# A two-block transformer kernel on one core: tokens and result with channels on partitions, instead of transposes at both ends

## What was changed

The host joins the meta tokens and the tokens and hands them over as one array, channels on partitions, in the layout of `hT`; the gain of the first norm comes in its own small array in the same way. The device loads four pairs of chunks straight into `hT`, between the halves of the first weight panels. The transposes of the tokens, of the gain, the copies of DVE and the matmuls on zeros between them go; the run of zeros ahead grows from 9 to 11 calls. At the end the transposes, the copies of ACT and `outT` go, and SP stores from `hT` in four stores; the host turns the result.

```diff
         @block.sync
         def _(sp):
-            sp.dma_start(c1[:, 0:P], a["c1"][:, 0:P]).then_inc(sem["ident_in"], 16)
-            x_rows = a["x"].rearrange("b (j p) d -> p (b j) d", p=P)
-            sp.dma_start(xin[:, :, 0:D // 2], x_rows[:, :, 0:D // 2]).then_inc(sem["x_in0"], 16)
-            sp.dma_start(xin[:, :, D // 2:D], x_rows[:, :, D // 2:D]).then_inc(sem["x_in1"], 16)
+            def tokens_in(pair):
+                two = slice(2 * pair, 2 * pair + 2)
+                sp.dma_start(hT[:, two, :], a["tokens"][:, two, :]).then_inc(sem[f"x_in{pair}"], 16)
+
+            tokens_in(0)
...
                 if l == 0:
-                    for s in range(2):
-                        load(sp, 0, s, whole(w_in, 0, DC, s * PANEL))
+                    first, second = whole(w_in, 0, DC, 0)
+                    load(sp, 0, 0, [first])
+                    for pair in (1, 2):
+                        tokens_in(pair)
+                    sp.wait_ge(sem["wlo"], 2)
+                    sp.dma_start(stage[:, 0, 4:8, :], second[2]).then_inc(panel_in[1], 16)
+                    tokens_in(3)
+                    sp.dma_start(c1[:, 0:P], a["c1"][:, 0:P]).then_inc(sem["ident_in"], 16)
+                    load(sp, 0, 1, whole(w_in, 0, DC, PANEL))
                     parameter_rows()
...
-            for ready, c0, c1_ in ((2, 0, 4), (3, 4, 6), (5, 6, 8)):
-                cols = slice(c0 * P, c1_ * P)
-                sp.wait_ge(sem["out_ready"], ready)
-                sp.dma_start(out[:, cols].rearrange("(j p) d -> p j d", p=P), outT[:, :, cols]).then_inc(sem["stored"], 16)
-            sp.wait_ge(sem["stored"], 3 * 16)
+            def store(c0, n, rnd):
+                for c in range(c0, c0 + n):
+                    sp.wait_ge(lin_read[c % 4], rnd)
+                sp.dma_start(out[:, c0:c0 + n, :], hT[:, c0:c0 + n, META:T]).then_inc(sem["stored"], 16)
+
+            store(0, 4, R_ALL - 1)
+            store(4, 2, R_ALL)
+            store(6, 1, R_ALL)
+            store(7, 1, R_ALL)
+            sp.wait_ge(sem["stored"], 4 * 16)
...
-            warm(9)
-            pe.wait_ge(sem["ident_in"], 16)
-            pe.wait_ge(sem["x_in0"], 32)
-            for c in range(DC):
-                if c == 1:
-                    pe.wait_ge(sem["gain_in"], 16)
-                    nc.tensor.transpose(aux[3][:, 0:DC], grow[:, :], ident[0:DC, 0:DC]).then_inc(sem["gain_turned"], 1)
-                if c >= 4:
-                    pe.wait_ge(sem["h0"], c - 3)
-                if c == DC // 2:
-                    pe.wait_ge(sem["x_in1"], 16)
-                cols = slice(c * P, c * P + P)
-                nc.tensor.transpose(lin[c % 4][:, 0:META], metain[:, cols], ident[0:META, 0:META])
-                for j in range(2):
-                    t = nc.tensor.transpose(lin[c % 4][:, META + j * P:META + (j + 1) * P], xin[:, j, cols], ident)
-                t.then_inc(sem["turned"], 1)
-                if c > 1:
-                    warm(1)
+            warm(11)
...
                 for p in range(5):
                     down(1, p, (0, 1))
-                    if p == 1:
-                        for j in range(2):
-                            for c in range(4):
-                                pe.wait_ge(lin_read[c], R_ALL - 1)
-                                t = nc.tensor.transpose(aux[j][:, c * P:(c + 1) * P], final(c, j), ident)
-                            t.then_inc(sem["turned_back"], 1)
-                    if p == 3:
-                        turned_back(aux[2], 4)
-                        turned_back(aux[2], 5).then_inc(sem["turned_back"], 1)
                 down(1, 5, (0,))
                 down(1, 5, (1,))
-                turned_back(aux[3], 6).then_inc(sem["turned_back"], 1)
-                turned_back(lin[0], 7).then_inc(sem["turned_back"], 1)
...
             for pair in range(DC // 2):
-                act.wait_ge(sem["h0"], 2 * pair + 2)
+                act.wait_ge(sem[f"x_in{pair}"], 16)
                 raw_hi(xH, slice(0, T), 0, gain0, 0, 2 * pair)
-                if pair in (1, 2):
-                    split_hi(act, 0, 0, [pair - 1])
+                if pair in (0, 2):
+                    split_hi(act, 0, 0, [pair // 2])
...
-            for c in range(DC):
-                dve.wait_ge(sem["turned"], c + 1)
-                v.tensor_copy(hT[:, c, :], lin[c % 4][:, 0:T]).then_inc(sem["h0"], 1)
-                if c % 2 and c > 2:
-                    dve.wait_ge(sem["h0"], c - 1)
-                    raw_lo(xL, xH, slice(0, T), c // 2, gain0, 0, c - 3)
-            split_lo(dve, 0, 0)
-            dve.wait_ge(sem["h0"], DC)
-            raw_lo(xL, xH, slice(0, T), DC // 2, gain0, 0, DC - 2)
+            dve.wait_ge(sem["gain_in"], 16)
+            for pair in range(DC // 2):
+                if pair == 3:
+                    split_lo(dve, 0, 0)
+                dve.wait_ge(sem[f"x_in{pair}"], 16)
+                raw_lo(xL, xH, slice(0, T), pair + 1, gain0, 0, 2 * pair)
             split_lo(dve, 0, 1)
...
     given = {name: _np.ascontiguousarray(inputs[name]) for name in INPUTS}
+    tokens = _np.concatenate([given.pop("meta_tokens"), given.pop("x")[0]])
+    given["tokens"] = _np.ascontiguousarray(tokens.T.reshape(DC, P, T).transpose(1, 0, 2))
+    given["first_gain"] = _np.ascontiguousarray(given["norm_mix"][0].reshape(DC, P).T)
...
-    out = nc.dram_tensor("out", (1, SEQ, D), _mybir.dt.float32, kind="ExternalOutput").ap()
-    build(nc, a, tables["places"], out.rearrange("b t d -> (b t) d"))
+    out = nc.dram_tensor("out", (DC, P, SEQ), _mybir.dt.float32, kind="ExternalOutput").ap()
+    build(nc, a, tables["places"], out.rearrange("c p t -> p c t"))
     r = _run(nc, [arrays], core_ids=[0])
-    return r.results[0]["out"]
+    return _np.ascontiguousarray(r.results[0]["out"].reshape(1, D, SEQ).transpose(0, 2, 1))
```

More of the change, by code:

```diff
@@ L241, in build @@
         sem = {name: ctx.enter_context(nc.semaphore(name)) for name in PER if name not in ("panel_in", "lin_read")}
-        for name in ("ident_in", "gain_in", "x_in0", "x_in1", "ones_in", "gain_turned", "gain_read", "tables_in", "h0", "rows", "zeroed", "blank", "scratch", "rows2_0", "rows2_1", "par_in", "stored", "turned", "turned_back", "out_ready", "cleared", "pe_stood", "dve_stood", *SECOND):
+        for name in ("ident_in", "gain_in", "x_in0", "x_in1", "x_in2", "x_in3", "ones_in", "tables_in", "rows", "zeroed", "blank", "scratch", "rows2_0", "rows2_1", "par_in", "stored", "turned", "cleared", "pe_stood", "dve_stood", *SECOND):
             sem[name] = ctx.enter_context(nc.semaphore(name))
@@ L405, in build @@
         assert f_at <= x_at
[L407 to L411, removed]
+        rows, s_at = tile("rows", [P, 2 * DEPTH, 2, P], arena + 12 * D)
         gain0, _ = tile("gain0", [P, DC], y_at + 3 * 1024)
@@ L933, in warm @@
                     mm(aux[2][:, 0:P], zero[:, 0, :], zero[:, 1, :])
-            warm(9)
-            pe.wait_ge(sem["ident_in"], 16)
-            pe.wait_ge(sem["x_in0"], 32)
-            for c in range(DC):
-                if c == 1:
-                    pe.wait_ge(sem["gain_in"], 16)
-                    nc.tensor.transpose(aux[3][:, 0:DC], grow[:, :], ident[0:DC, 0:DC]).then_inc(sem["gain_turned"], 1)
-                if c >= 4:
-                    pe.wait_ge(sem["h0"], c - 3)
-                if c == DC // 2:
-                    pe.wait_ge(sem["x_in1"], 16)
-                cols = slice(c * P, c * P + P)
-                nc.tensor.transpose(lin[c % 4][:, 0:META], metain[:, cols], ident[0:META, 0:META])
-                for j in range(2):
-                    t = nc.tensor.transpose(lin[c % 4][:, META + j * P:META + (j + 1) * P], xin[:, j, cols], ident)
-                t.then_inc(sem["turned"], 1)
-                if c > 1:
-                    warm(1)
+            warm(11)
             def parameters():
+                pe.wait_ge(sem["ident_in"], 16)
                 pe.wait_ge(sem["rows"], 12 * 16)
@@ L977, in layer @@
                 if l == 0:
-                    pe.wait_ge(sem["h0"], DC - 2)
                     multiply_raw(pe, 0, None, halves(0, xH, xL), T, 0)
@@ L1311, in first_pair @@
                 multiply(pe, m, 1, r, halves(1, hi, xL2), SEQ, behind_first=True)
[L1313 to L1318, removed]
-                for j in range(2):
-                    t = nc.tensor.transpose(b[:, (2 * j + c % 2) * P:(2 * j + c % 2 + 1) * P], final(c, j), ident)
-                return t
             def mlp2(name, which, m, r):
@@ L1490, in _ @@
             EXP_LN, SILU = "natural_log_exp_and_others", "silu_and_others"
-            act.dma_start(metain[:, :], a["meta_tokens"]).then_inc(sem["x_in0"], 16)
-            act.dma_start(grow[:, :], a["norm_mix"][0].rearrange("(c p) -> c p", p=P)).then_inc(sem["gain_in"], 16)
+            act.dma_start(gain0[:, :], a["first_gain"]).then_inc(sem["gain_in"], 16)
             act.dma_start(c1[:, P:early], a["c1"][:, P:early]).then_inc(sem["ones_in"], 16)
@@ L1508, in raw_hi @@
```

(24 more changed lines are left out.)

## The computation

```python
def rms_norm(x, g):
    xf = x.astype(jnp.float32)
    y = xf * lax.rsqrt(jnp.mean(xf * xf, axis=-1, keepdims=True) + EPS)
    return (y * g.astype(jnp.float32)).astype(x.dtype)

def first_block(x, meta_tokens, norm_mix, w_in, ...):
    meta = jnp.broadcast_to(meta_tokens.astype(x.dtype)[None], (Bsz, N_META, x.shape[2]))
    h = jnp.concatenate([meta, x], axis=1)
    for l in range(DEPTH):
        n = rms_norm(h, norm_mix[l])
        h = h + hybrid_mixer(n, w_in[l], ...)
        n = rms_norm(h, norm_ffn[l])
        h = h + conv_gated_mlp(n, w_up[l], conv_ffn[l], w_down[l])
    return h[:, N_META:]

def reference(x, meta_tokens, ...):
    x = first_block(x, meta_tokens, ...)
    return second_block(x, ...)      # two more layers of mixer and MLP
```

## Where the time went without the edit

| what | value |
|---|---|
| time, median of 3 runs | 1581.89 us (1580.0 to 1582.49) |
| time of the profiled execution | 1582.13 us |
| its span | 1580.3 us |
| granted TensorE clock, mean | 0.998 |
| PE busy | 1568.6 us, 99% of the span |
| DVE busy | 1162.4 us, 74% |
| ACT busy | 888.7 us, 56% |
| POOL busy | 64.1 us, 4% |
| DMA moved | 262.79 MB, mean 166 GB/s |

### Its profile

The page is one execution under the profiler, slowest core; times in us unless marked ns, Lnnn a source line. Parts: engine busy times, 40 slices in busy tenths (PEclk is TensorE's granted clock), DMA queues, the critical chain, the costliest instruction groups (busy, mean ns, idle before and its releaser), DMA issues.

```text
span 1580.3 us, 34673 instructions
## 1 busy us (share of the span) xinstructions
PE 1568.6 (99%) x12667; PEld 1535.6 (97%) x12667; DVE 1162.4 (74%) x1920; ACT 888.7 (56%) x1396; POOL 64.1 (4%) x60
## 2 busy tenths in 40 slices
PE   9999999999999999999999999999999999999999
PEld 8989899999999998899999999999999999999999
DVE  7879877766569698777665668888756757688863
ACT  5565656555455665665554565666545456466653
POOL 3101001000000110010000000000010000100000
PEclk9999999999999999999999999999999999999999
DMA  6744254655646542457666546466565545656563
GB/s 197 218 150 121 68 160 148 199 169 170 184 142 180 154 138 81 134 161 219 197 189 187 176 137 182 152 200 185 181 186 184 167 136 161 190 156 200 183 189 120
DMA packets 274545, 262.79 MB, mean 166 GB/s; under 512 B 20537, under 2 KB 272869, under 8 KB 274451
## 3 DMA queue, kind: packets, MB, share of 16 engines
q1 hardware_dynamic: 272883, 257.49, 52.8%
q0 software_dynamic: 1376, 3.87, 0.9%
q10 hardware_dynamic: 192, 0.14, 0.0%
HBM read 256.70 MB, written 3.43 MB: 165 GB/s over the span
## 4 chain that ended last, share of the span: by engine, by line
PE 88%; DVE 8%; issue 2%; ACT 2%; DMA 0%; DVEq 0%; ACTq 0%
PE lin L557 24%; PE lin L560 24%; PE lin L565 23%; PE aux L923 6%; PE lin L923 3%; PE lin L611 3%; DVE wL L544 2%; PE lin L644 1%; PE lin L582 1%; DVE nT L2582 1%; DVE nL L2587 1%; PE aux L560 1%; PE aux L557 0%; PE aux L565 0%; DVE ML L2225 0%
## 5 line engine op out<-in xcount | busy, mean ns | idle before, releaser
L535 ACT ACTIVATE wH<-stage 128x1024 fp32r<-128x1024 f32 x488 | 493.5, 1049 | 459.5 <-PE lin L560 318.0
L544 DVE TENSOR_TENSOR wL<-stage,wH 128x1024 fp32r<-128x1024 f32 x488 | 571.8, 1215 | 127.5 <-PE lin L565 67.7
L557 PE MATMUL lin<-nH,wH 128*128 128x256 f32 (+2 forms) x2256 | 558.1, 286 | 0.8 <-DVE u L2631 0.6
L560 PE MATMUL lin<-nL,wH 128*128 128x256 f32 (+2 forms) x2256 | 553.3, 284 | 0.0
L557 PEld LDWEIGHTS lin<-nH,wH 128*128 128x128 f32 x2256 | 424.4, 188 | 4.2 <-issue 2.2
L560 PEld LDWEIGHTS lin<-nL,wH 128*128 128x128 f32 x2256 | 425.5, 189 | 0.9 <-issue 0.7
L565 PE MATMUL lin<-nH,wL 128*128 128x256 f32 (+2 forms) x2256 | 294.9, 283 | 0.0
L565 PEld LDWEIGHTS lin<-nH,wL 128*128 128x128 f32 x2256 | 281.5, 188 | 0.0
L557 PE MATMUL lin<-aH,wH 128*128 128x256 f32 (+1 forms) x704 | 172.4, 284 | 0.0
L560 PE MATMUL lin<-aL,wH 128*128 128x256 f32 (+1 forms) x704 | 172.2, 284 | 0.0
L560 PEld LDWEIGHTS lin<-aL,wH 128*128 128x128 f32 x704 | 132.8, 189 | 0.0
(11 more groups left out here) (421 smaller groups left out, 2151.5 us busy)
## 6 DMA issues: line engine op xcount, KB each, us to landing
stage<-in_w_up SPq DMA_DIRECT2D x88, 512.0 KB, 4.7
stage<-in_ffn_w_up SPq DMA_DIRECT2D x88, 512.0 KB, 4.5
stage<-in_w_in SPq DMA_DIRECT2D x52, 512.0 KB, 4.7
stage<-in_w_down SPq DMA_DIRECT2D x40, 512.0 KB, 3.7
stage<-in_ffn_w_down SPq DMA_DIRECT2D x40, 512.0 KB, 4.4
stage<-in_w_gate SPq DMA_DIRECT2D x32, 512.0 KB, 4.6
stage<-in_even_w_in SPq DMA_DIRECT2D x24, 512.0 KB, 4.6
stage<-in_w_out SPq DMA_DIRECT2D x16, 512.0 KB, 4.0
```

What stands on the lines that cost most here:

```text
L535: nc.scalar.activation(wH[:, s, ks, 0:n], stage[:, s, ks, 0:n], ACT.Copy).then_inc(sem["whi"], 1)
L544: nc.vector.tensor_tensor(wL[:, s, ks, 0:n], stage[:, s, ks, 0:n], wH[:, s, ks, 0:n].bitcast(F32), ALU.subtract).then_inc(sem["wlo"], 1)
L557: mm = nc.tensor.matmul(banks[b][0:rows_, 0:width], wH[:, s, k, cols], xh, start=start and n == 0, stop=False)
L560: mm = nc.tensor.matmul(banks[b][0:rows_, 0:width], wH[:, s, k, cols], xl, start=False, stop=False)
```

## Expected

The prediction took PE to bound the kernel almost everywhere, so only its two ends mattered. It summed 5.5 + 1.4 + 0.9 = 7.8 us, from 1581.89 to 1574.1 us, with a range from 1571.0 to 1577.5 us.

## Timing with the edit

The edit hardly moved the run time (-0.36%).

In six runs each, the changed kernel took 1574.97 us (1573.12 to 1576.94) and the kernel before 1581.43 us (1578.83 to 1582.5): a ratio of 0.9964, 95% interval 0.9952 to 0.9976. The gain is 6.5 us between the medians. The profiled execution of the changed kernel took 1575.3 us with a span of 1573.5 us and a mean granted clock of 0.999; against the span of 1580.3 us before, that is 6.8 us.

What follows compares the result with a forecast made beforehand.

Steps and rivals of the forecast that it cites:

- 5.5 us at the start: Start of the kernel: the mean square moves from 22.21 to about 16.7 us, 5.5 us gained.
- 1.4 us for the transposes at the end: End, between the last products: four transposes cost 0.48 us of PE, so removing twelve gains 1.4 us.
- 0.9 us behind the last addition: End: the last store no longer waits from 1576.89 to 1577.83 for a transpose and copy, 0.9 us gained.
- That PE's ends alone matter, and where the squares would start: Whole kernel: PE bounds it almost everywhere, so only its ends matter; at the start, squares begin at 10.6 instead of 16.06.
- That the 5.5 us gained up to the mean square would stay, with the parameter rows landed around 15 us and no gaps of PE behind: Start, behind the mean square: rows land around 15 us, in time, and PE runs without gaps, so the 5.5 us stays.
- That the mean square's 22.21 us was the kernel's own start: Start of the kernel before: the profile's 22.21 us for the mean square was the base of the 5.5 us gain.
- The end: Last products and stores: 1.4 us from twelve transposes and 0.9 us behind the last addition; the store itself stays.
- The way to the slower side: Start: half-clock products, late parameter rows and second panel cost over 7.8 us, about 1584 us; slower by over 0.2%: chance 0.02.

## Afterwards

### Why the prediction was right in its time and wrong in part of its reasons

The prediction was 1574.1 us, from 5.5 us at the start, 1.4 us for the transposes at the end and 0.9 us behind the last addition. The time was 1574.97 us.

**The main cause.** The measured 6.5 us come from both ends. The end gives 2.4 us in each execution that was traced. The rest is mostly the start, 3.7 us between the two profiles, and 3.2 us of those are there because TensorE's clock rose late in the profiled execution of the kernel before, while its tokens had to pass through that engine. Seven traces with one start or the other show it. Their clock records begin with the rise to the full clock; "behind the panel" is the first product on the normalized tokens, behind all that waits on the start (all in us):

| kernel | clock rose | second panel's first product | behind the panel |
|---|---|---|---|
| before | 17.77 | 24.38 | 36.75 |
| before, without its matmuls on zeros ahead | 15.90 | 24.65 | 37.02 |
| before, with the new stores alone | 5.28 | 21.20 | 33.55 |
| changed | 5.88 | 20.67 | 33.04 |
| changed, a second trace | 6.93 | 20.85 | 33.23 |
| changed, with the old end | 7.05 | 21.31 | 33.66 |
| changed, without its matmuls on zeros ahead | 11.63 | 20.28 | 32.65 |

The old start takes 3.2 to 3.5 us longer when the clock rises late. Up to the rise two of its transposes took 0.69 us and four products 1.11, where they took 0.44 and 0.67 with an early rise. The new start loses nothing by a rise at 11.63 us. So the change takes the tokens off a path that passed through TensorE at a moment when its clock may be low. Against an old start with an early rise it is worth 0.5 us (33.04 against 33.55), and between 0.9 us gained and 0.1 us lost in the other traces of the table.

**Luck in the number.** The 24.38 us of the one profile were, by later times, not the kernel's usual start. Measured again on two chips, the kernel before took 1579.06 us (31 runs) and 1579.21 us (21 runs), not 1581.43, and the changed kernel, measured beside the second of these, 1575.38: a gain of 3.8 us, half of the 7.8 us that the prediction added up. Among executions with the same mean granted clock, about one in six of these 52 lies 2 us or more above the rest, as a late rise would put it. This share is an estimate from their times, since the moment of the rise is on record for traced executions alone. That more of the first six runs had a late rise fits their times (1578.83 to 1582.5 us), but isn't shown.

The page "TensorE: Matmul & The Clock Gate" of the Trainium skill, section "Part 4: PE-mode transpose", says that the full clock does not engage for transpose-mode work. The traces here don't decide it. In the kernel before and in the one without its matmuls on zeros, the clock stayed low through all the transposes of the tokens and rose 3.0 and 0.8 us into the products. But in the changed kernel without its matmuls on zeros it also stayed low through 5.0 us of products, with no transpose among them. And once the clock was up, at 5.28 us in the kernel with the new stores alone, the transposes ran at the fast pace to their end. The same page, "Part 1: The HAM clock gate", calls the ramp variable from run to run. The rises of the old start at 5.28 and 17.77 us, with the same 18 matmuls on zeros from 1.56 us on, agree.

**That PE's ends alone matter, and where the squares would start:** right. The squares were forecast at 10.6 and came at 10.72 us, the mean square at 16.7 and came at 16.90.

**That the 5.5 us gained up to the mean square would stay, with the parameter rows landed around 15 us and no gaps of PE behind:** this step failed. PE's transposes of the parameter rows wait on a count that also holds two small loads, `dt_bias` and `a_log`, which PE doesn't read. `a_log` was issued at 12.28 us and landed at 19.7, because the two loads, which spread four values at a time, moved only 1 to 2 GB/s for some 4 us. PE waited 1.34 us, and the 5.3 us that the mean square had gained became 3.7. With these two loads counted apart, the second panel's products came 1.6 us earlier, but a new wait of 1.10 us for DVE's low parts of the weights took most of it back, and 0.46 us was left (32.58 against 33.04). So behind the loads stands DVE, and in that trace 4.2 us were left of the start's lead over the profile of before (32.58 against 36.75), not 5.3.

**That the mean square's 22.21 us was the kernel's own start:** not asked, and wrong. One profile was taken as the kernel. The low pace could be read in it: the prediction looked at the order of the rows and not at their durations, which change from 1.11 to 0.66 us for the same four matmuls.

**The end:** right, with both sizes a little off. The twelve transposes gave 1.20 us and not 1.4. The 0.48 us that the prediction counted for four of them are the step from the start of the last product before them (1565.74 us, and not a product that ended at 1565.70) to the next (1566.21), and they hold the step of about 0.12 us from one product to the next that would be there anyway. The stretch behind the last addition gave 1.26 us and not 0.9, as the last store is also smaller and landed in 1.7 us where the old one took 2.1.

**The way to the slower side**, first products at half the clock and parameter rows and second panel late, did happen in its parts, and each part was small. Products at half the clock cost nothing, as PE has 2 us of slack ahead of the mean square while POOL adds; the two late loads cost 0.46 us behind the panel; a clock that fell in that slack cost 0.2 us in one trace and 0.6 in another (33.23 and 33.66 against 33.04).

So the time was right by partly opposite errors: against the profile of before, the start was taken 1.8 us too large, and 0.6 us in the untouched middle and 0.2 us at the end made up for some of it. Only the end's share is shown for every traced execution; the start's is 3.7 us against one profile with a late rise, and about 0.5 us against an early one.

### What to carry to other kernels

Before a start or an end is costed from a profile, compare the durations of equal matmuls along it; a chain that passes through TensorE in the first microseconds carries the state of its clock. Here the kernel before ran such a chain at half pace up to 17.77 us in its one profile, and took 3.2 us less in a trace where the clock rose at 5.28 us. So measure the kernel before more than once, too: six of its runs put the gain at 6.5 us, and 21 others at 3.8. When a stage is brought forward, ask what its semaphores count besides the data it reads, and what the next engine's work will allow: here a load that PE never reads took 1.6 us of the lead at the second panel, and 0.5 us of it behind the panel, where DVE would have taken the rest. A lead at one instruction is not a gain until it has passed the next merging point of two engines.

### What the runs showed of the hardware

The granted clock in the windows view reads 1.00 from 1.5 to 20 us of the kernel before, while its matmuls ran at half pace and its kept record begins only with the rise at 17.77 us; in the run with a recorded 0.50 the same four matmuls took the same 1.11 us. At the very start the pace of the matmuls is the better witness, and the mean granted clock of an execution leaves a slow start out.

The clock could also fall in the changed start, in the gap of 2 us before the mean square. In the second trace of the changed kernel:

```profile
16.93 2.83 PE L932 MATMUL aux<-sq,c 128*128 128x272 f32 x6 [2.06 <-POOL sq L885]
19.55 1.55 PE L954 MATMUL aux<-c,rows 128*128 128x128 f32 x8
```

The granted clock from 18 to 20 us was 0.50 there, and the six matmuls took 2.83 instead of 1.61 us. It cost 0.2 us behind the second panel (33.23 against 33.04), as the wait for the two small loads hid the rest. With the old end put back it fell in the same place. In the first trace of the changed kernel, with the same gap of 2.06 us, it did not.
